# A hybrid encoder on one core: the attention scores of odd tiles move to the PSUM bank of the weighted values

## The chip, the cores and the metric

The kernel runs on one core of a Trainium2 chip. The metric is the device time of one execution in microseconds (us); lower is better. Engines: PE is TensorE's matmul row and PEld its weight loads, DVE is VectorE, ACT is ScalarE, POOL is GpSimd, SP is SyncE.

## The reference

Two sequences of 512 tokens go through a two-layer trunk with 1024 features. The part that the change touches is the dilated attention of layer A: eight heads of 128 features, each with three window groups, whose outputs are joined by a softmax over their log-sum-exps.

```python
DIL_GROUPS = ((128, 1), (512, 4), (2048, 16))
DIL_HEADS = 8

def dilated_window_group(q, k, v, window, dil):
    ...
    s = jnp.einsum('bnirhe,bnjrhe->bnrhij', qb, kn).astype(F32) * (E ** -0.5)
    ...
    s = jnp.where(valid[None, :, :, None], s + bias[None, None, None], NEG)
    m = jnp.max(s, axis=-1, keepdims=True)
    p = jnp.exp(s - m)
    l = jnp.sum(p, axis=-1, keepdims=True)
    o = jnp.einsum('bnrhij,bnjrhe->bnirhe', (p / l).astype(v.dtype), vn)
    lse = (m + jnp.log(l))[..., 0]
    ...

def dilated_mixer(qkv):
    ...
    wts = jax.nn.softmax(jnp.stack(lses, 0), axis=0)
    o = jnp.sum(wts[..., None] * jnp.stack(outs, 0).astype(F32), axis=0)
    return o.reshape(Bn, S, DIL_WIDTH)
```

After it come the memory attention and output projection of layer A, and the whole of layer B (gated linear attention), none of which is edited.

## The kernel before

The program is written by hand, one instruction stream per engine, with semaphores between the streams; nothing reorders it. The PSUM tiles are `z_ps` (two of one bank), `s_ps` and `t_ps` (two banks each), `o_ps` and `v_ps` (one bank each).

**Slots.** The stage `dilated` works through its eight heads (0 to 7) in 35 slots a head, numbered u. In slot u the PE makes one **product** (`product`, lines 276 to 304): 12 matmuls of 128x512 that are one of the seven products of a Strassen scheme for a pair of projection columns. Five pairs (p = 0 to 4) of seven products (i = 0 to 6) fill the 35 slots. A projection's weights come by DMA into `w_raw`, POOL forms their sums there (`weight_sum`, lines 249 to 261), ACT rounds them to `w_hi` (`op_split_hi`, line 270), and DVE subtracts to get `w_lo` (`op_split_lo`, line 274). Both splits are made four slots ahead of the product that reads them, in a ring of five. ACT and DVE also evict the products from PSUM into `qkv` (lines 736 and 745).

**Attention in the slots.** Between the products stand the parts of the attention of the same head, and from slot 35 on (slots 0 to 4 of the next head's count) its end. On the PE: `scores(h, n)` in slot 20 + n, n = 0 to 7, one tile of 128 queries against 512 keys of the groups; `turn_values(h, m)` (line 920), which transposes the values of a group into `v_ps`, in slots 26, 27, 28, 29, 33 and 35; `turn_probs` (line 908), from slot 29 on; and `weighted_values` (lines 933 and 937) into `o_ps`, in slots 35 and 38. Within a slot the order is product, weighted values, turned values, scores, turned probabilities.

On DVE, one slot later than the scores: `softmax_in(h, n)` (lines 1065 to 1071), which adds the bias, takes the row maxima out of PSUM and raises `max_done`; `move_values(h, m)` (line 1109), which empties `v_ps` and raises `v_ready`; in slot 27 also `join(h, 1)` (lines 1078 to 1094). On ACT: `exps(h, n)` (lines 972 and 974), which needs `softmax_in`'s maxima (`neg_done`). DVE's slot u is: eviction of the product of slot u - 1, `w_lo` for slot u + 4, `softmax_in(u - 21)`, `move_values`, `join`. ACT's slot u is: eviction, `w_hi` for slot u + 4, `exps(u - 21)`. So a slot of DVE needs the `w_hi` of the same slot, and ACT's next `w_hi` stands behind `exps`, which needs DVE's maxima.

**What the scores wait for.** All eight score tiles of a head are written to the first bank of `s_ps`. So `scores(h, n)` waits for the maxima of the tile before:

```python
T = NT * h + n
need(pe, max_done, T)
```

`turn_values(h, m)` has a wait of the same kind, since all six turns of a head share `v_ps`:

```python
need(pe, v_ready, NG * NS * h + m)
```

that is, turn m waits until `move_values(h, m - 1)` is done. `o_ps` is written by `weighted_values` and read by `finish` (line 1119, slots 36 and 39, that is 1 and 4 of the next head), and by nothing else in this stage.

Of the kernel before, what the change touches and what calls it, by code (L numbers as in the profile page):

```python
# [28 lines left out]
P = 128  # L29
D = 1024  # L30
KC = D // P
SEQ = 512
NS = 2
TOK = NS * SEQ
NT = TOK // P
# [23 lines left out]
SCALE = float(HD) ** -0.5  # L59
# [21 lines left out]
def need(engine, semaphore, count):  # L81

    if not isinstance(count, int) or count > 0:
        engine.wait_ge(semaphore, count)  # L84
# [28 lines left out]
def build(nc, A):  # L113
    with ExitStack() as top:
# [20 lines left out]
        s_ps = ps("s_ps", 1024)  # L135
        t_ps = ps("t_ps", 1024)
        o_ps = ps("o_ps", 512)
# [610 lines left out]
        def dilated(qkv, work, h_hi, h_lo, y_stored, ended):  # L748
# [7 lines left out]
            with ExitStack() as st:  # L756
                q0, k0 = qkv[:, 0, :], qkv[:, 1, :]
                x = [work[:, s * 8 * 2 * P:(s + 1) * 8 * 2 * P].rearrange("p (t k) -> p t k", t=8) for s in range(NS)]
                v = work[:, 4096:4096 + NG * NT * HD].rearrange("p (g t e) -> p g t e", g=NG, t=NT)
                bias = work[:, 7168:8192].rearrange("p (n k) -> p n k", n=4)  # L760
# [17 lines left out]
                TPS = SEQ // P  # L778
# [7 lines left out]
                def ordinal(h, s):  # L786
                    return NS * h + 1 - s
# [90 lines left out]
                @block.tensor  # L878
                def _(pe):
                    def scores(h, n):  # L880
                        s, t = 1 - n // TPS, n % TPS
                        T = NT * h + n
                        need(pe, max_done, T)
                        j = PAIRS_HEAD * h + 2
                        if t == 0:
                            pe.wait_ge(z_dve, 3 * j + 2 if s == 1 else 3 * j + 3)
                            if s == 0:
                                pe.wait_ge(z_act, 4 * j + 4)
                        q = slice(s * SEQ + t * P, s * SEQ + (t + 1) * P)
                        if t < TPS - 1:  # L890
                            pe.matmul(s_ps[:, 0:2 * P], q0[:, q], k0[:, s * SEQ + t * P:s * SEQ + (t + 2) * P],
                                      start=True, stop=True)
                        else:
                            pe.matmul(s_ps[:, 0:P], q0[:, q], k0[:, q], start=True, stop=True)
                            pe.matmul(s_ps[:, P:2 * P], q0[:, q], k0[:, s * SEQ:s * SEQ + P], start=True, stop=True)
                        pe.matmul(s_ps[:, 2 * P:3 * P], qkv[:, 2, q], qkv[:, 3, q], start=True, stop=True)
                        pe.matmul(s_ps[:, 3 * P:4 * P], qkv[:, 4, q], qkv[:, 5, q], start=True, stop=True)\
                            .then_inc(qk_done, 1)

                    def turn_probs(h, n):  # L900

                        which, half = n // 2, n % 2
                        s, kind = 1 - which // 2, which % 2
                        pe.wait_ge(p_ready, 4 * h + which + 1)
                        need(pe, pt_ready, NT * h + n)
                        for c in range(4):
                            t = TPS * (1 - kind) + 2 * half + c // 2
                            tr = pe.transpose(t_ps[:, c * P:(c + 1) * P], x[s][:, t, c % 2 * P:(c % 2 + 1) * P], ident[:])
                        tr.then_inc(tr_done, 1)

                    def turn_values(h, m):
                        g, s = V_ORDER[m]
                        j = PAIRS_HEAD * h + (3 if m < 4 else 4)
                        if (g, s) == (1, 0):
                            pe.wait_ge(z_act, 4 * j + 4)
                        else:
                            pe.wait_ge(z_dve, 3 * j + {(0, 1): 1, (1, 1): 2, (0, 0): 3, (2, 1): 1, (2, 0): 3}[g, s])
                        need(pe, v_ready, NG * NS * h + m)
                        for i in range(TPS):
                            tr = pe.transpose(v_ps[:, i * P:(i + 1) * P],  # L920
                                              qkv[:, 6 + g % 2, s * SEQ + i * P:s * SEQ + (i + 1) * P], ident[:])
                        tr.then_inc(vtr_done, 1)

                    def weighted_values(h, s):
                        pe.wait_ge(pt_ready, NT * h + (4 if s == 1 else 8))
                        pe.wait_ge(v_ready, NG * NS * h + (5 if s == 1 else 6))
                        need(pe, y_done, ordinal(h, s))
                        turned_nat = x[s][:, 0:TPS, :].rearrange("p t (u q) -> p (t u) q", u=2)
                        out_nat = o_ps[:].rearrange("p (r b a) -> p b r a", r=RES, b=TPS)
                        for j in range(TPS):  # L930
                            two = slice(2 * j - 1, 2 * j + 1) if j else slice(0, 8, 7)
                            to = slice(j - 1, j + 1) if j else slice(0, 4, 3)
                            pe.matmul(out_nat[:, to, :, :], v[:, 0, s * TPS + j, :], turned_nat[:, two, :], start=(j == 0),
                                      stop=False, skip_group_check=True)
                        for r in range(TPS):
                            for g in (1, 2):
                                mm = pe.matmul(o_ps[:, r * P:(r + 1) * P], v[:, g, s * TPS + r, :],
                                               x[s][:, TPS + r, (g - 1) * P:g * P], start=False,
                                               stop=(r == TPS - 1 and g == 2), skip_group_check=True)
                        mm.then_inc(pv_done, 1)  # L940

                    def attention(h, u):

                        if u == 35:
                            weighted_values(h, 1)
                        if u == 38:
                            weighted_values(h, 0)
                        if u in VT:
                            turn_values(h, VT[u])
                        if SC <= u < SC + 8:  # L950
                            scores(h, u - SC)
                        if u in TURN:
                            turn_probs(h, TURN[u])

                    def head(h, before, start, slots):
                        for u in range(start, slots):
                            product(pe, h_hi, h_lo, PAIRS_HEAD * h + u // OPS, u // OPS, u % OPS, u)
                            if before is not None:
                                attention(before, SLOTS_HEAD + u)
                            if slots == SLOTS_HEAD:  # L960
                                attention(h, u)
                    head(0, None, OPS, SLOTS_HEAD)
                    with pe.Fori(1, H8) as h:
                        head(h, h - 1, 0, SLOTS_HEAD)
                    head(H8, H8 - 1, 0, OPS * MEM_HEADS)
# [87 lines left out]
                def _(dve):  # L1053
                    def softmax_in(h, n):
                        s, t = 1 - n // TPS, n % TPS
                        T = NT * h + n
                        dve.wait_ge(qk_done, T + 1)
                        if t == 0:
                            need(dve, pv_done, ordinal(h, s) - 1)
                        if n == 0:  # L1060
                            dve.wait_ge(bias_in, 16)
                            need(dve, bias_ready, h)
                        carrier(dve)
                        kind = 0 if t == 0 else 2 if t == TPS - 1 else 1
                        dve.tensor_tensor_reduce(x[s][:, t, :], s_ps[:, 0:2 * P], bias[:, kind, :], SCALE, -3e38,
                                                 ALU.add, ALU.max, mx[:, t % 2, 0:1])
                        dve.tensor_tensor_reduce(x[s][:, TPS + t, :], s_ps[:, 2 * P:4 * P], bias[:, 3, :], SCALE,
                                                 -3e38, ALU.add, ALU.max, mx[:, t % 2, 1:2]).then_inc(max_done, 1)
                        dve.wait_ge(max_done, T + 1)
                        dve.tensor_scalar(nat[s][:, t, 0:1], mx[:, t % 2, 0:1], -1.0, None, ALU.mult)  # L1070
                        dve.tensor_scalar(both[s][:, 1, t, 0:1], mx[:, t % 2, 1:2], -1.0, None, ALU.mult)\
                            .then_inc(neg_done, 1)
# [808 lines left out]
        with ExitStack() as layer:  # L1881


            qkv = sb("qkv", [P, 8, TOK], stack=layer)
# [761 lines left out]
```

## Time and profile before

| | |
|---|---|
| median of 3 runs | 2252.23 us (2248.18 to 2253.43) |
| the profiled execution | 2254.23 us |
| its span | 2252.6 us |
| PE busy in the span | 2094.9 us (93%) |
| PEld, DVE, ACT, POOL busy | 1707.4, 1177.1, 839.6, 525.8 us |
| mean granted clock of TensorE | 0.958 |
| the stage `dilated` | from about 122 to 1068 us of the span |
| scores of head 0 and of head 7 begin | 137.6 and 983.4 us |

Times in rows are microseconds from the start of the span. A PE row's length covers the pipeline: matmuls of 128x512 start 0.23 us apart and each shows 0.40 us, so two PE rows are compared by their starts. `x2` marks a matmul that the trace shows as two instructions. "[0.20 <-DVE mx L1067]" behind a row is idle time of that engine just before it, and what ended it. Lines 891 and 894 are the first matmul of a score tile, line 920 the turned values, line 1067 the maxima, line 1109 the move out of `v_ps`.

### The profile page before, as it was taken

Reading aid. Unit: us, or ns where it says so; the run is one execution under the profiler, and the core shown is the slowest. Engines: PE = TensorE matmul, PEld = TensorE weight load, DVE = VectorE, ACT = ScalarE, POOL = GpSimd, SP = SyncE. Lnnn points to the kernel's source line nnn. Section 1 sums busy time; section 2 is a strip of 40 time slices with the busy share of each in tenths; the row PEclk is TensorE's granted clock in tenths of the full one; section 3 lists DMA queues with packets and bytes.
Section 4 is the critical chain, followed back from the end, with each engine's and each line's share of the span. In section 5 each row is a group of like instructions: output and inputs, shape, how many; then the busy total and the mean of one; then the engine's idle time right before and its main releaser. Section 6 shows DMA issues by size and latency. Waiting matters only on the chain. (4 is left out here: it accounts for less than half of the span.)

```text
span 2252.6 us, 29111 instructions
## 1 busy us (share of the span) xinstructions
PE 2094.9 (93%) x10172; PEld 1707.4 (76%) x10172; DVE 1177.1 (52%) x2047; ACT 839.6 (37%) x1518; POOL 525.8 (23%) x394
## 2 busy tenths in 40 slices
PE   5799999999999999999987998999898987998998
PEld 4578888787888788888776786778787875886786
DVE  6755464647363645555344434576868583433423
ACT  5333443434253434343344312343434442334310
POOL 4623232323232222323100023132323231000010
PEclk7899999999999999999989998999999998999998
DMA  7122222121112112212123522210101012222612
GB/s 263 42 57 62 57 57 70 47 70 52 61 51 74 47 59 59 64 56 62 54 91 103 160 67 101 71 29 20 57 19 56 19 37 75 63 60 63 189 56 93
DMA packets 210834, 157.21 MB, mean 70 GB/s; under 512 B 8625, under 2 KB 196305, under 8 KB 210514
## 3 DMA queue, kind: packets, MB, share of 16 engines
q1 hardware_dynamic: 205842, 147.68, 21.7%
q0 software_dynamic: 4928, 8.70, 1.6%
q8 instruction: 37, 0.61, 0.1%
q14 instruction: 27, 0.22, 0.0%
HBM read 128.99 MB, written 27.36 MB: 69 GB/s over the span
## 5 line engine op out<-in xcount | busy, mean ns | idle before, releaser
L274 DVE TENSOR_TENSOR w_lo<-w_raw,w_hi 128x512 fp32r<-128x512 f32 x303 | 271.8, 898 | 354.6 <-ACT w_hi L270 354.0
L198 PE MATMUL z_ps<-b_parts,w_hi 128*128 128x512 f32 x656 | 271.0, 413 | 20.4 <-ACT g_gate L208 12.3
L270 ACT ACTIVATE w_hi<-w_raw 128x512 fp32r<-128x512 f32 x308 | 192.5, 626 | 229.3 <-PE z_ps L303 101.6
L200 PE MATMUL z_ps<-b_parts,w_lo 128*128 128x512 f32 x656 | 265.4, 405 | 0.0
L301 PE MATMUL z_ps<-ah_hi,w_hi 128*128 128x512 f32 x608 | 249.1, 410 | 11.6 <-DVE ah_lo L587 9.0
L303 PE MATMUL z_ps<-ah_hi,w_lo 128*128 128x512 f32 x608 | 243.2, 400 | 0.0
L302 PE MATMUL z_ps<-ah_lo,w_hi 128*128 128x512 f32 x608 | 242.4, 399 | 0.0
L199 PE MATMUL z_ps<-b_parts,w_hi 128*128 128x512 f32 x560 | 228.0, 407 | 0.0
L183 DVE TENSOR_TENSOR w_lo<-w_raw,w_hi 128x1024 fp32r<-128x1024 f32 (+1 forms) x65 | 119.4, 1837 | 140.4 <-ACT w_hi L179 139.9
L198 PEld LDWEIGHTS z_ps<-b_parts,w_hi 128*128 128x128 f32 x656 | 128.5, 196 | 55.2 <-issue 25.2
L2121 POOL TENSOR_TENSOR g_E<-g_E,g_q 128x1024 f32<-128x1024 f32 x28 | 91.2, 3259 | 292.1 <-ACT g_E L2323 278.1
L301 PE MATMUL t_ps<-ah_hi,w_hi 128*128 128x512 f32 x352 | 144.6, 411 | 8.0 <-DVE ah_lo L587 6.6
L200 PEld LDWEIGHTS z_ps<-b_parts,w_lo 128*128 128x128 f32 x656 | 127.8, 195 | 30.6
L301 PEld LDWEIGHTS z_ps<-ah_hi,w_hi 128*128 128x128 f32 x608 | 116.1, 191 | 39.4 <-issue 10.8
L303 PE MATMUL t_ps<-ah_hi,w_lo 128*128 128x512 f32 x352 | 140.4, 399 | 0.0
L302 PE MATMUL t_ps<-ah_lo,w_hi 128*128 128x512 f32 x352 | 140.3, 399 | 0.0
L303 PEld LDWEIGHTS z_ps<-ah_hi,w_lo 128*128 128x128 f32 x608 | 115.9, 191 | 27.8
L302 PEld LDWEIGHTS z_ps<-ah_lo,w_hi 128*128 128x128 f32 x608 | 116.5, 192 | 25.2
L249 POOL TENSOR_TENSOR w_raw<-w_raw 128x512 f32<-128x512 f32 x44 | 57.1, 1298 | 322.9 <-DMA w_raw<-in_a_win 316.7
L199 PEld LDWEIGHTS z_ps<-b_parts,w_hi 128*128 128x128 f32 x560 | 110.0, 196 | 23.6
L736 ACT ACTIVATE qkv<-z_ps 128x512 f32<-128x512 f32 (+2 forms) x132 | 65.5, 515 | 152.6 <-PE z_ps L303 151.2
L301 PE MATMUL s_ps<-ah_hi,w_hi 128*128 128x512 f32 x272 | 111.4, 409 | 1.8 <-DVE ah_lo L587 1.8
(418 smaller groups left out, 4372.5 us busy)
## 6 DMA issues: line engine op xcount, KB each, us to landing
w_raw<-in_a_win SPq DMA_DIRECT2D x220, 256.0 KB, 3.0
w_raw<-in_b_win SPq DMA_DIRECT2D x33, 512.0 KB, 4.1
y_scratch<-y SPq DMA_DIRECT2D x16, 512.0 KB, 2.8
w_raw<-in_a_wout SPq DMA_DIRECT2D x8, 768.0 KB, 5.7
w_raw<-in_b_wout SPq DMA_DIRECT2D x8, 768.0 KB, 6.1
xt_scratch<-work SPq DMA_DIRECT2D x2, 2048.0 KB, 10.6
w_raw<-in_a_wmem SPq DMA_DIRECT2D x8, 512.0 KB, 4.5
ares<-xt_scratch POOLq DMA_DIRECT2D x8, 512.0 KB, 3.8
```

The costliest lines, as they stand in the source:

```text
L183: dve.tensor_tensor(w_lo[slot][:, 0:nk, :], w_raw[slot][:, 0:nk, :], w_hi[slot][:, 0:nk, :].bitcast(F32), ALU.subtract).then_inc(lo_done, 1)
L198: pe.matmul(z_ps[s][:, 0:width], w_hi[slot][:, k, :], hi[k][:, tok], start=(k == 0), stop=False)
L199: pe.matmul(z_ps[s][:, 0:width], w_hi[slot][:, k, :], lo[k][:, tok], start=False, stop=False)
L200: mm = pe.matmul(z_ps[s][:, 0:width], w_lo[slot][:, k, :], hi[k][:, tok], start=False, stop=(k == nk - 1))
L249: pool.tensor_tensor(raw["X"], raw["A21"], raw["A22"], ALU.add).then_inc(s_sum, 1)
L270: act.activation(op_ring(w_hi, u), op_raw[i], ACT.Copy).then_inc(hi_op, 1)
L274: eng.tensor_tensor(op_ring(w_lo, u), op_raw[i], op_ring(w_hi, u).bitcast(F32), ALU.subtract).then_inc(lo_op, 1)
L301: pe.matmul(out, a_hi[:, k, :], h_hi[:, i, k, :], start=first, stop=False, skip_group_check=True)
L302: pe.matmul(out, a_hi[:, k, :], h_lo[:, i, k, :], start=False, stop=False, skip_group_check=True)
L303: mm = pe.matmul(out, a_lo[:, k, :], h_hi[:, i, k, :], start=False, stop=(k == 3), skip_group_check=True)
L736: part = act.activation(o, b, func)
L2121: pool.tensor_tensor(E[n % 2][:, 0, :], E[n % 2][:, 0, :], a[:], ALU.mult).then_inc(op_done, 1)
```

## The change

Tiles with odd n are written to `o_ps` in place of the first bank of `s_ps`, and DVE reads them there. A score tile now waits for the maxima of the tile two before it (`T - 1`). Tile 1, the first of a head in `o_ps`, also waits until `finish` has read the weighted values of the head before (`y_done`), and the first weighted values of a head wait until all eight tiles have their maxima (`max_done`). The instructions, their order on each engine and their sizes stay.

```diff
                     def scores(h, n):
                         s, t = 1 - n // TPS, n % TPS
                         T = NT * h + n
-                        need(pe, max_done, T)
+                        need(pe, max_done, T - 1)
+                        if n == 1:
+                            need(pe, y_done, NS * h)
                         j = PAIRS_HEAD * h + 2
+                        out = (s_ps, o_ps)[n % 2]
...
                         if t < TPS - 1:
-                            pe.matmul(s_ps[:, 0:2 * P], q0[:, q], k0[:, s * SEQ + t * P:s * SEQ + (t + 2) * P],
+                            pe.matmul(out[:, 0:2 * P], q0[:, q], k0[:, s * SEQ + t * P:s * SEQ + (t + 2) * P],
                                       start=True, stop=True)
...
                     def weighted_values(h, s):
                         pe.wait_ge(pt_ready, NT * h + (4 if s == 1 else 8))
                         pe.wait_ge(v_ready, NG * NS * h + (5 if s == 1 else 6))
+                        if s == 1:
+                            pe.wait_ge(max_done, NT * h + NT)
                         need(pe, y_done, ordinal(h, s))
...
                         kind = 0 if t == 0 else 2 if t == TPS - 1 else 1
-                        dve.tensor_tensor_reduce(x[s][:, t, :], s_ps[:, 0:2 * P], bias[:, kind, :], SCALE, -3e38,
+                        scores = (s_ps, o_ps)[n % 2]
+                        dve.tensor_tensor_reduce(x[s][:, t, :], scores[:, 0:2 * P], bias[:, kind, :], SCALE, -3e38,
                                                  ALU.add, ALU.max, mx[:, t % 2, 0:1])
```

The other matmuls of `scores` and the second reduction of `softmax_in` change their tile in the same way.

## Rows read from the trace of the kernel before

**Rows 1.** Stretches view: length, busy (instructions) by engine, clock, DMA.
```profile
122.00:1068.00 946.00, 936.61 (x4527) 766.43 (x4526) 499.58 (x1150) 373.10 (x820) 261.25 (x228) 1.00 0.21 59
```

**Rows 2.** View of line 891: idle before it, us, times.
```profile
  DVE mx L1067: 17.7, 23
```

**Rows 3.** The same for line 894.
```profile
  DVE mx L1067: 2.7, 8
```

**Rows 4.** The same for line 920.
```profile
  DVE work L1109: 9.0, 22
```

**Rows 5.** Timeline of PE, head 1: start, length, instruction, [idle before it].
```profile
259.49 0.59 PE L891 MATMUL s_ps<-qkv 128*128 128x256 f32 x2
...
263.17 0.59 PE L891 MATMUL s_ps<-qkv 128*128 128x256 f32 x2
...
267.21 0.70 PE L891 MATMUL s_ps<-qkv 128*128 128x256 f32 x2 [0.20 <-DVE mx L1067]
...
275.14 0.69 PE L891 MATMUL s_ps<-qkv 128*128 128x256 f32 x2
...
278.93 0.59 PE L891 MATMUL s_ps<-qkv 128*128 128x256 f32 x2
...
286.73 0.60 PE L920 MATMUL v_ps<-ident,qkv 128*128 128x128 f32 x4
...
290.88 0.66 PE L920 MATMUL v_ps<-ident,qkv 128*128 128x128 f32 x4
```

**Rows 6.** Waits in the scoring of head 1: total us, times, longest.
```profile
ACT work L972 <- DVE both L1071: 14.2, 8, 2.7
...
DVE w_lo L274 <- ACT w_hi L270: 10.4, 6, 2.6
...
ACT qkv L736 <- PE z_ps L303: 2.6, 2, 2.2
...
DVE qkv L745 <- PE s_ps L303: 1.0, 1, 1.0
...
DVE qkv L745 <- PE z_ps L303: 0.7, 1, 0.7
```

**Rows 7.** Timeline of DVE, head 1.
```profile
276.85 0.69 DVE L274 TENSOR_TENSOR w_lo<-w_raw,w_hi 128x512 fp32r<-128x512 f32 x1 [0.93 <-ACT w_hi L270]
...
280.22 0.69 DVE L274 TENSOR_TENSOR w_lo<-w_raw,w_hi 128x512 fp32r<-128x512 f32 x1 [0.32 <-ACT w_hi L270]
...
285.25 0.69 DVE L1109 COPY work<-v_ps 128x512 f32<-128x512 f32 x1
...
290.14 0.68 DVE L1109 COPY work<-v_ps 128x512 f32<-128x512 f32 x1
```

**Rows 8.** Timeline of ACT, head 1.
```profile
278.57 0.51 ACT L972 ACTIVATE work<-work,nat 128x256 f32<-128x256 f32 x1 [1.76 <-DVE both L1071]
```

**Rows 9.** Timeline of POOL, head 1.
```profile
277.58 1.31 POOL L257 TENSOR_TENSOR w_raw<-w_raw 128x512 f32<-128x512 f32 x1
```

**Rows 10.** Timeline of PE, head 3.
```profile
521.35 0.70 PE L891 MATMUL s_ps<-qkv 128*128 128x256 f32 x2 [1.16 <-DVE mx L1067]
...
534.16 0.66 PE L920 MATMUL v_ps<-ident,qkv 128*128 128x128 f32 x4 [0.50 <-DVE work L1109]
```

**Rows 11.** Timeline of DVE, head 3.
```profile
517.96 2.58 DVE L274 TENSOR_TENSOR w_lo<-w_raw,w_hi 128x512 fp32r<-128x512 f32 x1 [0.93 <-ACT w_hi L270]
...
533.42 0.68 DVE L1109 COPY work<-v_ps 128x512 f32<-128x512 f32 x1
```

**Rows 12.** Timeline of POOL, head 3.
```profile
517.86 0.80 POOL L829 DMA_DIRECT2D stat_mem<-nat  x1 [10.88 <-ACT work L974]
518.68 1.30 POOL L257 TENSOR_TENSOR w_raw<-w_raw 128x512 f32<-128x512 f32 x1
```

**Rows 13.** Timeline of PE, head 7.
```profile
1014.82 0.66 PE L920 MATMUL v_ps<-ident,qkv 128*128 128x128 f32 x4
```

**Rows 14.** Timeline of DVE, head 7.
```profile
1014.08 0.68 DVE L1109 COPY work<-v_ps 128x512 f32<-128x512 f32 x1
```

More of the change, by code:

```diff
@@ L890, in scores @@
                         if t < TPS - 1:
-                            pe.matmul(s_ps[:, 0:2 * P], q0[:, q], k0[:, s * SEQ + t * P:s * SEQ + (t + 2) * P],
+                            pe.matmul(out[:, 0:2 * P], q0[:, q], k0[:, s * SEQ + t * P:s * SEQ + (t + 2) * P],
                                       start=True, stop=True)
                         else:
[L894 to L897, printed above, removed]
+                            pe.matmul(out[:, 0:P], q0[:, q], k0[:, q], start=True, stop=True)
+                            pe.matmul(out[:, P:2 * P], q0[:, q], k0[:, s * SEQ:s * SEQ + P], start=True, stop=True)
+                        pe.matmul(out[:, 2 * P:3 * P], qkv[:, 2, q], qkv[:, 3, q], start=True, stop=True)
+                        pe.matmul(out[:, 3 * P:4 * P], qkv[:, 4, q], qkv[:, 5, q], start=True, stop=True)\
                             .then_inc(qk_done, 1)
@@ L1064, in softmax_in @@
                         kind = 0 if t == 0 else 2 if t == TPS - 1 else 1
-                        dve.tensor_tensor_reduce(x[s][:, t, :], s_ps[:, 0:2 * P], bias[:, kind, :], SCALE, -3e38,
+                        scores = (s_ps, o_ps)[n % 2]
+                        dve.tensor_tensor_reduce(x[s][:, t, :], scores[:, 0:2 * P], bias[:, kind, :], SCALE, -3e38,
                                                  ALU.add, ALU.max, mx[:, t % 2, 0:1])
-                        dve.tensor_tensor_reduce(x[s][:, TPS + t, :], s_ps[:, 2 * P:4 * P], bias[:, 3, :], SCALE,
+                        dve.tensor_tensor_reduce(x[s][:, TPS + t, :], scores[:, 2 * P:4 * P], bias[:, 3, :], SCALE,
                                                  -3e38, ALU.add, ALU.max, mx[:, t % 2, 1:2]).then_inc(max_done, 1)
```

## The prediction

> **What bounds the kernel now.** I read the stretches first. In the stage that the change touches, 122 to 1068 us, the PE is busy 936.6 of 946 us at the full granted clock, while DVE is busy 499.6 and ACT 373.1 [rows 1]. So time is lost there only where the PE stands still, and the view of the lines says where: before the scores, waiting for the maxima of the tile before, 17.7 us in 23 waits and 2.7 us in 8 [rows 2, 3], and before the turned values, waiting for `move_values`, 9.0 us in 22 [rows 4]. The change goes at the first two. Their 20.4 us are 0.9% of the kernel, and what the PE could gain if nothing else held it.
>
> Next comes the question that the totals can't answer: who sets the pace between scores 0 and the last of these waits? For that I read one undisturbed head in order of time. From scores 0 to scores 1, with no wait, is 3.68 us: a product and a score tile. Scores 0 to scores 5 then ought to take 18.40 us and take 278.93 - 259.49 = 19.44 [rows 5]. The PE loses 1.04 us there. The waits of the same stretch show that DVE and ACT run in a closed loop: ACT waits for DVE's maxima before all eight `exps`, DVE waits for ACT's `w_hi` before six `w_lo` [rows 6]. A lap of it is 280.22 - 276.85 = 3.37 us [rows 7]: `exps`, `w_hi`, `w_lo`, maxima, and again. Both carry idle time that the other ends (DVE 0.93 and 0.32 us, ACT 1.76) [rows 7, 8], which is what two engines look like that wait for each other in turn. No row of DVE in this stretch waits for a score tile. What they take from the PE is three evictions (lines 745 and 736, 0.7, 1.0 and at most 2.6 us of waiting in all, the 2.2 of it at the head's start) [rows 6].
>
> Now the end of the loop. In slot 28 the PE wants to turn the values a third time and needs `move_values(h, 1)`, which in DVE's stream stands behind the maxima of tile 7. It ends at 290.14 + 0.68 = 290.82, and the PE starts at 290.88 [rows 7, 5], 0.06 us later. In head 3: 533.42 + 0.68 = 534.10, PE 534.16, here with a wait of 0.50 shown [rows 11, 10]. In head 7: 1014.76 and 1014.82 [rows 14, 13]. I looked at all eight heads: seven give 0.06 and head 0 gives 0.15. So **in every head the PE leaves slot 28 when DVE lets it**, however much or little it waited before.
>
> **The change part by part.**
>
> *The scores' wait, one tile later.* It now asks for a tile that is a slot of 3.7 us older. The latest maxima are those of head 3, where the PE waited 1.16 us before scores 5 [rows 10]. 3.7 covers that, so these waits go. In head 1 scores 5 then come at 259.49 + 18.40 = 277.89, 1.04 us earlier.
>
> *What is late next.* From scores 5 to the second turned values is 286.73 - 278.93 = 7.80 us [rows 5], so the PE arrives at 285.69. They need `move_values(1, 0)`, which ends at 285.25 + 0.69 = 285.94 [rows 7], so the PE starts at 286.00, having lost 0.31 of the 1.04. The next step takes 290.88 - 286.73 = 4.15, of which 0.03 was waiting: it is there at 290.12. It needs 290.82 and starts at 290.88, as before. The second wait takes the other 0.76. Net gain of head 1: 1.04 - 0.31 - 0.73 = 0.0, the 0.03 being the wait that stood there already. In head 3 the PE gains 1.04 + 1.16 and some tenths of restart, about 2.3 us, and meets the same gate at 534.10.
>
> *Does the gate itself move?* Only if the loop was held by the PE. The eviction of `z_ps` ends before 280.22, where DVE still waits 0.32 us for ACT's `w_hi` [rows 7]: having it earlier moves nothing. After the `s_ps` eviction the next `w_lo` stands again one lap on. ACT's one wait in slot 28 (2.6 - 2.2 = 0.4 us) [rows 6] precedes a `w_hi` whose `w_lo` stands behind `join` on DVE. I take 0. The bounds: nothing, and at most the 0.7 + 1.0 us of DVE's eviction waits in each head, 13.6 us in all; the row at 280.22 is the nearest and says nothing.
>
> *The waits added.* `y_done` for tile 1 is raised in slot 4 of the next head and asked for in slot 21; `max_done` for the weighted values is raised in slot 28 and asked for in slot 35. Each is over by some seven slots or more, 7 x 2.8 us of products at least. Cost 0, and the cover is so wide that I price no loss. Behind each on the PE stand only the products; none is delayed.
>
> *The other bank.* DVE reads 128x256 from PSUM as before; no operation is added. Cost 0.
>
> **Sum:** 8 heads x 0.0 = 0. The profiled execution took 2254.23 us, 2.0 above the median of the runs shown (2252.23). I set the forecast against the median: **2252 us**.
>
> Perfetto Trace Analysis, a page of the Trainium skill, says under "Matmuls" that independent matmul groups should rotate through different PSUM banks, so that evacuating one overlaps the next group's matmuls. By that rule the waits before the scores are a plain gain, and it is the first rival below.
>
> **The rivals.**
>
> *Faster: the waits go and do not come back.* This holds if DVE's loop moves up with the PE, through the evictions, or if the tie in slot 28 is chance. Price: 4 heads like head 1 at 1.04 us and 4 like head 3 at 2.3 us, 13.4 us, so 2239; the top is 20.4 us, so 2232. For it: the PE is the engine that is full, and three evictions a head do wait for it. Against: 0.06 us in head after head, and the 0.32 us at 280.22.
>
> *Slower: a race in slot 25 falls the other way.* In head 1 `w_lo` starts at 276.85 and takes 0.69 us, POOL's sum starts at 277.58, 0.73 later [rows 7, 9]. In head 3 `w_lo` starts at 517.96 and takes 2.58, with POOL's DMA issue at 517.86 and its sum at 518.68, 0.72 later [rows 11, 12]. Four of eight heads go the long way. It is 2.58 - 0.69 = 1.89 us each, in the loop and so at the gate. Were all heads to fall so, that is 4 x 1.89 = 7.6 us, 2260; the reverse is 2245. It decides once POOL's sum starts under about 0.73 us after `w_lo`. For it: a hundredth of a microsecond separates the cases. Against: both start from ACT's `exps`, and no PE time is in between. It also makes executions differ when nothing changed: one head is worth 1.9 us, about 0.1%.
>
> SBUF — State Buffer, a page of the Trainium skill, says under "Who interferes with whom" that DVE and GpSimd share one port pair by an exclusive lock. Its section on the two sides adds that whichever instruction starts first holds the pair throughout. By that rule a `w_lo` that starts before the sum takes 0.69, and head 3 shows 2.58; so I go by the rows.
>
> *It does nothing at all.* If DVE's maxima were late by over a slot, the scores would still wait; the largest wait, 1.16 us, against 3.7 rules this out, and the time would be the same.
>
> **How the numbers follow.** About 0.2% (4.5 us) is what a measurement of this kernel can tell from no change. Same: 0.74. Faster: 0.15, most of it the first rival, some of it the race. Slower: 0.11, the race and what I don't see. The likeliest case alone, with two heads of the race either way, is 2248 to 2256. To leave out no more than 2 in 10 the range takes in part of both rivals: 2242 to 2259.
>
> **What would show it.** Right: the idle time before the score tiles falls from 20.4 to about 0. That before the turned values rises from 9.0 to 20 or more, in slots 27 and 28. The PE still starts its turned values in slot 28 some 0.06 us after `move_values(h, 1)`, and scores 0 of one head to scores 0 of the next stays what it was for the same outcome of the race. Wrong: the turned values in slot 28 start earlier relative to scores 0 than 31.39 us (head 1), which would mean that the loop moved; or the scores still wait.

## The result, and the profile after

The changed kernel is **slower**: 2256.74 us median of 22 runs (2243.67 to 2259.99), against 2248.84 us for the kernel before (22 runs, 2239.09 to 2257.07). The ratio is 1.0028, with a 95% interval of 1.0015 to 1.0040. Two repeats (e8 and e13 below) gave 1.0011 (0.9999 to 1.0023) and 1.0040 (1.0024 to 1.0055). The profiled execution took 2258.51 us, its span 2256.9 us. The forecast was 2252 us, no change.

Half of the picture is as predicted. The views of the two score lines show no idle time any more, where the kernel before had 17.7 and 2.7 us [rows 2, 3]. The view of the turned values, now line 923, shows 37.1 us where 9.0 stood [rows 4]; the columns are idle us and times.

```profile
  DVE work L1115: 37.1, 30
```

So the wait of the scores moved to slots 27 and 28. Whether the PE still leaves slot 28 when DVE lets it depends on the head. In head 4 of the changed kernel it does. The timeline of its PE and then of its DVE shows the turned values of slots 27 and 28 and the moves that they wait for:

```profile
653.48 0.65 PE L923 MATMUL v_ps<-ident,qkv 128*128 128x128 f32 x4 [2.10 <-DVE work L1115]
...
658.37 0.66 PE L923 MATMUL v_ps<-ident,qkv 128*128 128x128 f32 x4 [0.54 <-DVE work L1115]
```

```profile
652.74 0.69 DVE L1115 COPY work<-v_ps 128x512 f32<-128x512 f32 x1
...
657.64 0.68 DVE L1115 COPY work<-v_ps 128x512 f32<-128x512 f32 x1
```

The moves end at 653.43 and 658.32, and by these rows the PE starts 0.05 us after each, against 0.06 in [rows 5, 7]. Here the change costs and saves nothing. Head 3 is different. Its PE, then its DVE (first `w_lo` of slot 25, then the two moves):

```profile
528.23 0.40 PE L303 MATMUL z_ps<-ah_hi,w_lo 128*128 128x512 f32 x1
531.14 0.66 PE L923 MATMUL v_ps<-ident,qkv 128*128 128x128 f32 x4 [2.51 <-DVE work L1115]
...
532.59 0.77 PE L301 MATMUL s_ps<-ah_hi,w_hi 128*128 128x512 f32 x1
533.16 0.63 PE L302 MATMUL s_ps<-ah_lo,w_hi 128*128 128x512 f32 x1
533.59 0.63 PE L303 MATMUL s_ps<-ah_hi,w_lo 128*128 128x512 f32 x1
...
535.72 0.39 PE L302 MATMUL s_ps<-ah_lo,w_hi 128*128 128x512 f32 x1
535.95 0.40 PE L303 MATMUL s_ps<-ah_hi,w_lo 128*128 128x512 f32 x1
...
536.88 0.60 PE L923 MATMUL v_ps<-ident,qkv 128*128 128x128 f32 x4
```

```profile
519.72 2.57 DVE L274 TENSOR_TENSOR w_lo<-w_raw,w_hi 128x512 fp32r<-128x512 f32 x1 [1.02 <-ACT w_hi L270]
...
530.39 0.69 DVE L1115 COPY work<-v_ps 128x512 f32<-128x512 f32 x1
...
535.25 0.68 DVE L1115 COPY work<-v_ps 128x512 f32<-128x512 f32 x1
```

The PE starts its last matmul of slot 27's product at 528.23 and the turned values at 531.14: it stands still for 2.5 us in one piece. The move of slot 28 ends at 535.93, and the PE starts only at 536.88, 0.95 us later, without any wait before it. It was late on its own account: matmuls of 128x512, 0.23 us apart at 535.72, were 0.43 apart at 533.16. The stretches view of the same head (columns as in [rows 1]) has the reason in its granted clock:

```profile
500.00:528.00 28.00, 28.00 (x142) 23.47 (x141) 16.21 (x55) 13.22 (x37) 6.51 (x6) 1.00 0.17 47
528.00:531.00 3.00, 0.62 (x3) 0.19 (x1) 2.22 (x9) 1.24 (x6) 0.00 (x0) 1.00 0.04 11
531.00:537.00 6.00, 5.86 (x26) 4.92 (x27) 4.30 (x20) 2.75 (x10) 1.71 (x3) 0.72 0.39 104
537.00:545.00 8.00, 8.00 (x45) 6.57 (x44) 4.77 (x8) 3.69 (x7) 3.94 (x4) 1.00 0.33 78
```

The clock falls from 1.00 to 0.72 on average over 531 to 537 us; the trace's record has it at half, 1.2 in place of 2.4 GHz, for 3.4 us. In the kernel before, no stretch of the scoring is under 1.00.

The delay is not made up later in the head. These are scores 0 of heads 3, 4 and 5 of the changed kernel:

```profile
502.25 0.59 PE L894 MATMUL s_ps<-qkv 128*128 128x256 f32 x2
...
625.01 0.59 PE L894 MATMUL s_ps<-qkv 128*128 128x256 f32 x2
...
746.54 0.59 PE L894 MATMUL s_ps<-qkv 128*128 128x256 f32 x2
```

Head 3 takes 122.76 us to the next head's scores 0, and head 4, with a `w_lo` just as long and its clock up, takes 121.53. In the first profile of the kernel before, the four heads with a long `w_lo` took 121.53 to 121.90.

By heads, from the three profiles of the changed kernel. "Over the move" is how much later than 0.06 us after `move_values(h, 1)` (0.15 in head 0) the PE starts the turned values of slot 28.

| profile | heads with a `w_lo` over 2.2 us in slot 25 | heads with a fallen clock | over the move, those heads, us |
|---|---|---|---|
| changed, first | 6 | 4 | 2.09, 0.90, 0.86, 0.87 |
| changed again (e8) | 6 | 5 | 0.84, 0.79, 0.93, 0.61, 0.89 |
| changed, third (e13) | 8 | 3 | 0.88, 0.87, 0.84 |

In the 12 other heads the PE starts within 0.01 us of the gate. The sums are 4.7, 4.1 and 2.6 us, 3.8 us on average. The three ratios average 1.0026, 5.9 us.

### The profile page after: what moved, and what is told of

Same layout as the page of the kernel before. It is cut to its first block and busy times, and to the rows that moved or that the text cites. A ratio compares the mean times of both kernels' runs of the same rounds, so it can differ in the third digit from the quotient of the medians.

```text
span 2256.9 us, 29112 instructions
## 1 busy us (share of the span) xinstructions
PE 2091.3 (93%) x10172; PEld 1712.0 (76%) x10172; DVE 1175.5 (52%) x2047; ACT 839.6 (37%) x1518; POOL 526.8 (23%) x394
## 5 line engine op out<-in xcount | busy, mean ns | idle before, releaser
L274 DVE TENSOR_TENSOR w_lo<-w_raw,w_hi 128x512 fp32r<-128x512 f32 x303 | 278.1, 918 | 373.9 <-ACT w_hi L270 373.3
```

The lines of the kernel that those rows point to most:

```text
L274: eng.tensor_tensor(op_ring(w_lo, u), op_raw[i], op_ring(w_hi, u).bitcast(F32), ALU.subtract).then_inc(lo_op, 1)
```

## The experiments

There are sixteen runs, some of them of the same kernel; each gave a profile and times beside runs of the kernel before on the same chip. e1 to e4 shared one chip, e5 to e8 another, and e9 to e16 a third.

| run | median us | before, same chip | ratio, 95% interval | long `w_lo` in slot 25 | fallen clock |
|---|---|---|---|---|---|
| e1 bank only | 2252.67 | 2250.97 | 1.0006 (0.9990 to 1.0021) | 1 | 0 |
| e2 split wait | 2253.99 | 2250.97 | 1.0013 (0.9999 to 1.0028) | 6 | 3 |
| e3 POOL's order, changed | 2238.99 | 2250.97 | 0.9948 (0.9930 to 0.9967) | 0 | 0 |
| e4 POOL's order, before | 2239.26 | 2250.97 | 0.9944 (0.9923 to 0.9965) | 0 | 0 |
| e5 DVE's order, before | 2235.97 | 2250.98 | 0.9933 (0.9919 to 0.9947) | 0 | 0 |
| e6 DVE's order, changed | 2233.89 | 2250.98 | 0.9918 (0.9901 to 0.9935) | 0 | 0 |
| e7 turned values, bank | 2255.98 | 2250.98 | 1.0018 (1.0001 to 1.0036) | 8 | 7 |
| e8 changed again | 2253.86 | 2250.98 | 1.0011 (0.9999 to 1.0023) | 6 | 5 |
| e9 moves too, before | 2232.62 | 2251.53 | 0.9923 (0.9905 to 0.9942) | 0 | 0 |
| e10 filler | 2251.60 | 2251.53 | 1.0004 (0.9989 to 1.0020) | 6 | 0 |
| e11 before again | 2247.65 | 2251.53 | 0.9991 (0.9974 to 1.0008) | 4 | 0 |
| e12 bank only again | 2251.43 | 2251.53 | 1.0006 (0.9990 to 1.0023) | 4 | 0 |
| e13 changed, third | 2260.80 | 2251.58 | 1.0040 (1.0024 to 1.0055) | 8 | 3 |
| e14 filler again | 2252.76 | 2251.58 | 1.0015 (1.0001 to 1.0030) | 3 | 1 |
| e15 before, third | 2253.51 | 2251.58 | 1.0013 (0.9996 to 1.0030) | 5 | 0 |
| e16 bank only, third | 2252.81 | 2251.58 | 1.0005 (0.9986 to 1.0025) | 7 | 0 |

**e1: the bank alone.** The changed kernel with the old wait.

```diff
-                        need(pe, max_done, T - 1)
+                        need(pe, max_done, T)
```

> Odd score tiles in o_ps, but every tile waits for the maxima of the tile before, as in the kernel before. Clock theory (the change loses because its one long wait in slot 27 lets TensorE's granted clock fall): the waits are those of before, no stretch of the stage is below a clock of 1.00, same time as before, within 0.1%, and 6 us less than the changed kernel. Bank theory (it is the other bank, or what it does to the race in slot 25): slower than before by 4 to 6 us, as the changed kernel is.

1.0006, and no clock under 1.00 in the stage. e12 and e16 repeat this kernel with 1.0006 and 1.0005. In all three profiles the PE leaves slot 28 within 0.1 us of the move in heads 1 to 7 (0.15 in head 0), as before. So the bank theory finds no support: a cost of DVE reading `o_ps` and the PE writing it shows in no head, and the times bound it at some 0.2%.

**e2: the long wait cut in two.**

```diff
-                        need(pe, max_done, T - 1)
+                        need(pe, max_done, T if n == 5 else T - 1)
```

> The changed kernel, but tile 5 alone waits again for the maxima of tile 4. Clock theory: in heads with the long w_lo the wait is cut in two, some 2.3 us before scores 5 and under 1 us before the turned values of slots 27 and 28; if a wait of 2.3 us is enough for the clock to fall, it falls in slot 25 or 26 and the time is that of the changed kernel or up to 2 us less; if not, the time is that of before. Bank theory: slower than before by 4 to 6 us in either case.

The cut only moved the standstill to scores 5. Head 2, the PE around it:

```profile
396.91 0.40 PE L303 MATMUL z_ps<-ah_hi,w_lo 128*128 128x512 f32 x1
399.62 1.14 PE L894 MATMUL o_ps<-qkv 128*128 128x256 f32 x2 [2.31 <-DVE mx L1073]
...
401.27 0.77 PE L301 MATMUL s_ps<-ah_hi,w_hi 128*128 128x512 f32 x1
```

After those 2.31 us the clock falls there instead; 0.61 is its mean in this stretch:

```profile
400.00:404.00 4.00, 4.00 (x14) 3.30 (x14) 2.18 (x9) 2.13 (x8) 1.73 (x2) 0.61 0.03 1
```

It fell in three of eight heads. Scores 0 and the turned values of slot 28 show what that costs, in head 2, whose clock fell, and in head 4, whose clock stayed up:

```profile
378.74 0.59 PE L894 MATMUL s_ps<-qkv 128*128 128x256 f32 x2
...
413.26 0.65 PE L923 MATMUL v_ps<-ident,qkv 128*128 128x128 f32 x4
...
622.27 0.59 PE L894 MATMUL s_ps<-qkv 128*128 128x256 f32 x2
...
655.74 0.66 PE L923 MATMUL v_ps<-ident,qkv 128*128 128x128 f32 x4 [0.43 <-DVE work L1115]
```

That is 34.52 us against 33.47, with `w_lo` of the same 2.56 and 2.57 us; the other two heads whose clock fell, 5 and 6, take 34.45 and 34.51. The time, 1.0013, lies between the two kernels, and the interval doesn't part it from either.

**e3 and e4: without the race.** POOL forms its third sum before it issues the DMA of the statistics, in the changed kernel and in the one before.

```diff
-                        stats_out(h, 1)
                         weight_sum(pool, j + 4, 3)
+                        stats_out(h, 1)
```

> The changed kernel, but POOL makes its third weight sum of the fifth pair before it issues the DMA of the statistics. Clock theory: no w_lo in slot 25 over 1.6 us (it loses at most the 0.8 us of the DMA issue), waits before the turned values under 1.5 us, clock 1.00 throughout the stage, and 8 to 14 us less than the changed kernel, about 2244. Bank theory: the long w_lo goes too and gives 1.9 us in some six heads, 11 us, but 2 us or more over e4 stay.

> The kernel before with the same change of POOL's order. Clock theory: about 4 heads times 1.9 us less than before, so 2241 to 2243, and the same time as e3 within 2 us, since the gate in slot 28 sets both. Bank theory: less than e3 by 2 us or more.

POOL in head 1 of e3, then DVE's `w_lo` of slot 25:

```profile
274.38 1.28 POOL L257 TENSOR_TENSOR w_raw<-w_raw 128x512 f32<-128x512 f32 x1 [8.39 <-DVE w_lo L274]
276.88 0.81 POOL L829 DMA_DIRECT2D stat_mem<-nat  x1 [1.22 <-ACT work L979]
```

```profile
276.99 0.69 DVE L274 TENSOR_TENSOR w_lo<-w_raw,w_hi 128x512 fp32r<-128x512 f32 x1 [1.03 <-ACT w_hi L270]
```

The DMA issue still starts 0.11 us before `w_lo` (0.26 in head 0), which takes 0.69 all the same, in all 16 heads of e3 and e4. So it takes the sum behind the issue to make it long. Without long heads there is no long wait, the clock stays up, and the two kernels are level (2238.99 and 2239.26). The gain, 12 us, is larger than I expected from four heads. It is what six long heads would cost, and the three profiles of the kernel before have 4, 4 and 5, so some 3 to 4 us of it are not accounted for.

**e5 and e6: DVE's order.** In the slots of the scores DVE takes the maxima before it makes `w_lo`, in the kernel before and in the changed one. The call moves out of `attention`, which came after `w_lo`.

```diff
-                        if SC < u <= SC + 8:
-                            softmax_in(h, u - SC - 1)
...
+                            first = not gating and SC < u <= SC + 8
+                            if first:
+                                softmax_in(h, u - SC - 1)
                             if u + 4 < slots or not gating:
                                 op_split_lo(dve, PAIRS_HEAD * h + (u + 4) // OPS, (u + 4) % OPS, u + 4)
```

> The kernel before, but in each slot of the scores DVE takes the maxima first and makes w_lo after them, so ACT and DVE no longer wait for each other in one loop. Loop theory (that loop, not the PE, sets when slot 28 is left): the PE's waits before the scores go without any second bank, scores 0 to the turned values of slot 28 takes 30.3 to 31.0 us in every head instead of 31.4 or 33.5, and the kernel gains 10 to 17 us, 2234 to 2241. Rival (the PE's own wait on one bank sets it): waits before the scores stay at 0.3 us or more a tile and the gain is under 3 us.

> The changed kernel with the same order on DVE. Loop theory: within 1 us of e5, since nothing is left for the second bank to save; no wait of the PE in the scoring over 1 us and no stretch of the stage under a clock of 1.00. Rival (two banks pay once the loop is gone): 3 us or more below e5.

The ACT timeline of head 1 in e5 shows the loop opened: `w_hi` is now released by the PE's product, and the laps are 3.68 us, the PE's own slot, in place of 3.37 and extras:

```profile
273.77 0.63 ACT L270 ACTIVATE w_hi<-w_raw 128x512 fp32r<-128x512 f32 x1 [0.58 <-PE t_ps L303]
...
277.45 0.63 ACT L270 ACTIVATE w_hi<-w_raw 128x512 fp32r<-128x512 f32 x1 [0.59 <-PE z_ps L303]
```

Scores 0 and the turned values of slot 28, on the PE:

```profile
258.84 0.59 PE L891 MATMUL s_ps<-qkv 128*128 128x256 f32 x2
...
289.62 0.66 PE L920 MATMUL v_ps<-ident,qkv 128*128 128x128 f32 x4 [0.28 <-DVE work L1109]
```

That is 30.78 us by these rows, and 30.73 to 30.78 in all eight heads, with one bank for the scores and no wait at them. What is left is the last wait in slot 28, 0.28 us as shown. DVE there makes `w_lo` and then the move that the PE waits for:

```profile
288.28 0.68 DVE L274 TENSOR_TENSOR w_lo<-w_raw,w_hi 128x512 fp32r<-128x512 f32 x1
288.88 0.69 DVE L1109 COPY work<-v_ps 128x512 f32<-128x512 f32 x1
```

e6, with both banks, has the same stage to within 0.01 us: scores 0 of head 0 to scores 0 of head 7 is 832.46 us against 832.47. The 2 us between the medians lie within the intervals and outside this stretch.

**e7: one bank more for the turned values.** The changed kernel, with the second turned values of a head in the first bank of `t_ps`, where `move_values` then reads them.

```diff
-                        need(pe, v_ready, NG * NS * h + m)
+                        need(pe, v_ready, NG * NS * h + (m - 1 if m == 2 else 0 if m == 1 else m))
+                        to = t_ps if m == 1 else v_ps
                         for i in range(TPS):
-                            tr = pe.transpose(v_ps[:, i * P:(i + 1) * P],
+                            tr = pe.transpose(to[:, i * P:(i + 1) * P],
```

> The changed kernel, with the second turned values written to the first bank of t_ps, idle until slot 29, so that slots 27 and 28 wait for one move less. Gate theory (only the move of the values holds the PE): no wait in slot 27; the PE reaches slot 29 early and waits there for the move of the third turned values, 1 to 3 us in one piece, so the long wait moves on by two slots and the clock still falls in some heads; time that of the changed kernel within 3 us, or at best that of the kernel before. Rival (one bank more frees the PE): 5 us or more below the kernel before.

The waits of slots 27 and 28 are gone and one of 2.5 to 3.4 us stands in slot 29. The PE in head 3:

```profile
542.62 0.86 PE L924 MATMUL v_ps<-ident,qkv 128*128 128x128 f32 x4 [2.63 <-DVE work L1116]
...
543.98 0.78 PE L301 MATMUL s_ps<-ah_hi,w_hi 128*128 128x512 f32 x1
```

The clock fell in seven of eight heads. 1.0018, slower than the kernel before, as expected. It is the change under study once more, one slot further: the wait moves to the next gate, and is longer.

**e8: the changed kernel again.**

> The changed kernel as it is, for a second profile and on the chip of these runs. Clock theory: heads whose w_lo of slot 25 is long wait 2.2 to 3.4 us in slot 27; in some of them the granted clock falls to half for 3.4 us and the turned values of slot 28 start 0.8 us or more after the move that they need; in all other heads they start 0.06 us after it. Time 4 to 8 us over the kernel before. Bank theory: some head without a fallen clock starts them late too.

As in the table by heads in the section on the result. No head without a fallen clock was late; one with a fallen clock was late by less than the 0.8 us expected, 0.61 us over the move. The time, 2.9 us over the kernel before, is under the 4 to 8 expected.

**e9: the moves before `w_lo` too.** As e5, and in the same place `move_values` for slots 27 and 28, taken out of `attention` there.

```diff
                                 softmax_in(h, u - SC - 1)
+                                if u - 1 in VT:
+                                    move_values(h, VT[u - 1])
```

> As e5 (one bank for the scores, DVE's maxima before w_lo), and in slots 27 and 28 DVE also moves the turned values before it makes w_lo. Loop theory: the last wait of slot 28 goes too (0.44 us a head: 30.77 us becomes 30.33 from scores 0 to the turned values of slot 28), 3.5 us under e5, about 2232. Rival: the wait goes on to slot 29 and the time stays that of e5.

```profile
255.78 0.59 PE L891 MATMUL s_ps<-qkv 128*128 128x256 f32 x2
...
286.12 0.60 PE L920 MATMUL v_ps<-ident,qkv 128*128 128x128 f32 x4
```

30.34 us in this head 1 and 30.33 to 30.34 in all, with no wait of the PE left in the scoring. Scores 0 of head 0 to scores 0 of head 7 take 829.12 us against 832.47 in e5. The median, 2232.62 us, is the lowest of the study with the single bank of the kernel before; its ratio of 0.9923 is not parted from e5's and e6's.

**e10 and e14: a filler against the fallen clock.** The changed kernel with PE work that nothing reads.

```diff
+                        if u == 27:
+                            for _ in range(3):
+                                pe.matmul(t_ps[:, 0:2 * P], q0[:, 0:P], k0[:, 0:2 * P], start=True, stop=True)
                         if u in VT:
                             turn_values(h, VT[u])
```

> The changed kernel with three matmuls of 128x256 into the idle first bank of t_ps ahead of the turned values of slot 27, 1.3 us of PE work whose result nothing reads. Clock theory: the long waits of slot 27 shrink from 2.2 to 3.6 us down to 0.9 to 2.3, the clock stays at 1.00 in most or all heads, the turned values of slot 28 start 0.06 us after their move, or 0.1 to 0.2 us later in heads with a short w_lo, and the kernel with more PE work is 2 to 5 us faster than the changed one, at the time of the kernel before within 2 us. Rival (the fallen clock costs nothing that counts): the filler adds time or changes nothing.

> The kernel of e10 again. Clock theory: no stretch of the stage under a clock of 1.00, time of the kernel before within 2 us, 3 to 5 us under e13. Odds theory: over the kernel before by 2 us or more, by some 1.9 us for each further long head.

The PE in head 2 of e10, whose `w_lo` of slot 25 was long. The first row is the filler, then the turned values of slots 27 and 28:

```profile
407.91 1.46 PE L955 MATMUL t_ps<-qkv 128*128 128x256 f32 x6
410.41 0.66 PE L923 MATMUL v_ps<-ident,qkv 128*128 128x128 f32 x4 [1.04 <-DVE work L1118]
...
415.30 0.65 PE L923 MATMUL v_ps<-ident,qkv 128*128 128x128 f32 x4 [0.53 <-DVE work L1118]
```

The wait in slot 27 is 1.04 us. The whole stage of e10 stays at full clock, and the changed kernel's (second fence) does not:

```profile
122.00:1110.00 988.00, 977.92 (x4732) 806.30 (x4731) 517.88 (x1169) 384.76 (x840) 271.35 (x236) 1.00 0.21 59
```

```profile
122.00:1110.00 988.00, 971.13 (x4667) 800.08 (x4667) 512.06 (x1166) 384.29 (x839) 272.19 (x236) 0.99 0.21 59
```

With six long heads e10 takes the time of the kernel before (1.0004). More PE work took no more time. In e14 one head, the first, waited 2.0 us even so, and its clock fell, which the expectation had ruled out. In e13 and e14 the two kernels differ by 2260.80 - 2252.76 = 8.0 us, more than the 3 to 5 expected; part of that may be the race, since the profiles have 8 long heads against 3.

**e11, e12, e13, e15, e16: the odds of the race.**

> The kernel before as it is, for a second profile of the race in slot 25. If the change leaves the odds alone, 5 to 7 of 8 heads have a w_lo of over 2.3 us there, as in the profiles of the changed kernel; if a PE that waits at the scores makes the short outcome likelier, 4 or fewer, as in its first profile.

> The kernel of e1 again, for the same question: other bank, old wait. 5 to 7 long w_lo if the odds are the same for all, 4 or fewer if the wait at the scores changes them, and 5 to 7 if the bank does.

> The changed kernel, third profile. If the fallen clock is the whole loss: 3 to 5 us over e14 on the same chip, with the same number of long w_lo (5 to 8 of 8) in both. If the odds of the race carry part of it: e14 is itself 2 us or more over the kernel before.

> The kernel before, third profile. Odds the same for all kernels: with 39 of 64 heads so far, 5 long w_lo of 8. Odds lower where the PE waits at each tile: 3 of 8.

> The kernel of e1, third profile. The same question: 5 of 8 if the odds are the same, 3 of 8 if the PE's waits lower them.

Where the PE waits at each tile (before and bank only, six profiles), 25 of 48 heads are long: 4, 4, 5, 1, 4, 7. Where it doesn't (changed, e7, e10, e14), 37 of 48: 6, 6, 8, 8, 6, 3. The totals lean one way, but one and the same kernel gave 1, 4 and 7, so heads of a run are not independent draws. It isn't settled whether the change shifts the odds.

The traces say more on how the race goes. Head 0, where `w_lo` starts 0.26 us after POOL's DMA issue, is long in all 13 profiles that have DVE's and POOL's old order (all but e3 to e6 and e9), so chance comes in only in heads 1 to 7. There the outcome goes with the distance from the issue to `w_lo`, by thousandths of a microsecond: all 32 heads with 0.108 us or more are long, all 10 with 0.105 or less are short, and with 0.106 and 0.107 there are 26 short and 23 long. A short `w_lo` ends 0.03 to 0.04 us before POOL's sum starts, and each of the 68 long ones ends 0.56 us after the sum has ended.

## Why the prediction was wrong

The measured 2256.74 us lies inside the range of 2242 to 2259, but that is luck: the range was wide for the race and for waits that come or go, and the forecast itself, no change, did not hold.

- **The scores' waits go: right.** Tiles 0 to 7 are free of waits in every head of the changed kernel.
- **The wait moves to the turned values of slots 27 and 28, net gain zero: right for heads whose clock stays up.** e7 shows the wait going on to the next gate, and e5 and e9 that the order in DVE's loop, not the bank, was the limit.
- **The added waits and the other bank cost nothing: right, as far as the runs can tell**, by e1, e12 and e16 (1.0006, 1.0006 and 1.0005, each interval reaching 1.002 or a little over).
- **The step that failed is the sum for a head like head 3**: it gains "about 2.3 us, and meets the same gate", so its longer wait was entered at a cost of nothing. I took waiting time to be free wherever it stands. The kernel before spent it in pieces: 1.16 us at scores 5, 0.50 in slot 28 [rows 10]. The changed one spends 1.6 to 3.2 us in one piece in slot 27, and in 12 of 20 such heads the granted clock was at half for 3.4 us (6.8 in one) behind it. The length of the wait alone does not decide: the 12 waits were 1.9 to 3.2 us long, the other 8 were 1.6 to 2.7. The product of slot 28 then takes some 0.9 us longer than the gate allows. That is 3.8 us a run. The profiles show it head by head, within one kernel: 12 of 12 such heads are late, and none of the other 12. The filler of e10 and e14 points the same way: one of its 9 long heads fell, in place of 12 of 20. Its two ratios average 1.0010 against 1.0026, 3.6 us less, but they do not part the clock from the race: its profiles have 6 and 3 long heads against 6, 6 and 8, and the intervals are wide.
- **The rival on the slower side was the race, and it may carry as much of the loss.** It is real: POOL's order of e3 and e4 puts both kernels 12 us under the kernel before. From scores 0 of head 0 to scores 0 of head 7 the three profiles of the kernel before take 845.8, 843.3 and 845.8 us, those of the changed one 852.0, 852.3 and 853.4, which is 7.6 us more on average. The fallen clocks in these seven heads are worth 3.2 us of it. The changed kernel also has two long heads more on average there (5, 5 and 7 against 4, 3 and 4), worth 3.8 us at 1.9 each. Whether that is a shift of the odds by the change or chance stays open, and so does whether the race alone would have made the kernel slower.
- **When the race falls which way was not as predicted.** The prediction put the border at POOL's sum starting about 0.73 us after `w_lo`. In heads 1 to 7 it started 0.716 to 0.730 us after the long ones and 0.719 to 0.734 after the short ones, so that distance does not part them; the distance from the DMA issue does better, as shown above.
- **The rule on the shared port pair.** Head 3 of the kernel before has a `w_lo` that started ahead of POOL's sum and took 2.58 us [rows 11, 12]. I weighed that against the rule of SBUF — State Buffer, a page of the Trainium skill ("Who interferes with whom" and the two sides), that the first to start holds the pair. In e3 and e4 the DMA issue starts first and `w_lo` takes 0.69. The rows don't follow the start order: the 68 long `w_lo` all started ahead of the sum and ended 0.56 us after it. Why is not shown by any run.

Perfetto Trace Analysis, a page of the Trainium skill, says under "Matmul Optimizations" that the matmul engine scales its power with utilization and that matmuls should run back to back. The changed kernel's head 3 agrees: 0.43 us between matmuls after the standstill and 0.23 before it. I read the granted clock of 1.00 in [rows 1] as a given, when it stood beside waits that were short.

## What to carry to other kernels

Idle time of the PE has a price that depends on how it is cut: before merging short waits into one, look at how long the one will be, and at the granted clock of the stretches behind it. A buffer added in front of a closed loop of two other engines only moved the wait here; changing the order inside the loop (maxima first, `w_lo` after) took it away, with no second bank, and the kernel was 0.7 to 0.8% faster. When a wait ends at a fixed distance from another engine's instruction in every iteration, that engine's chain is the thing to shorten.

## What the runs showed of the hardware

- Of the standstills of the PE of 2.3 to 3.8 us between two starts in the scoring (changed three times, e2, e7, e14), 23 of 31 came with the clock at half, for 3.4 us and once for 6.8. Those of the kernel before, 1.6 us and less, did not, nor did the four of 2.0 to 2.1 us in e10 and e13.
- `w_lo` took 0.69 us or 2.4 to 2.6 us in slot 25. POOL's DMA issue 0.11 us ahead of it (0.26 in head 0) did nothing alone (16 of 16 heads at 0.69 in e3 and e4). With POOL's sum right behind the issue, 0.26 us made it long in 13 of 13 heads, and at 0.11 us either length came up, by thousandths of a microsecond. A long `w_lo` ended 0.56 us after POOL's sum, in 68 of 68. One long head is worth 1.9 us, at most 15 us a run, and so the race can be a large part, but not the whole, of the spread of the kernel before over 2239 to 2260 us. What follows scores 0 of head 7 also differs, by 5 us between its three profiles. e4, in 6 runs, stays within 2236 to 2241.
